# Layer 0's front in another order on every engine: statistics between the projection halves, first keys amid the modulation, pooling in parts

## What was changed

Nothing is added to or taken from the arithmetic. Instructions change places in the lists of PE, DVE and ACT, up to the end of the front; POOL's and SP's lists stay as they are.

- Block 0: the 16 key and value products (`kv_a(0)`, `kv_b(0)`) move between the second and the third modulation piece. `bias_rows` comes right after the fourth piece, then the first half of `q_mm`, and only then the closing products. `x_ones(1)` moves from the head of block 0 to its end, `squares(1)` on DVE behind the copies of the shift's row.
- Blocks 1 to 3: `kv_mm` is cut into `kv_a`, `kv_b`, `kv_close`, and `q_mm` into halves. The four `q_stat` of the block before stand between the key parts, the four `k_stat` between the query parts and the `u_tile`s. ACT and DVE follow.
- Block 4: `q_stat` and `k_stat` alternate.
- Blocks 5 to 8: the four parts of `pool` and their `mix` stand between the key parts and the `k_stat`s.
- The "A" pieces of the attention start one unit later: 4, 16, 28, 40 and 13, 25, 37, 49.

```diff
@@ tasks
-        first = 3 if h % 2 else 12
+        first = 4 if h % 2 else 13
@@ tensor (PE)
             for k, m in enumerate(ADA_ORDER):
+                if k == 2:
+                    x_ones(0)
+                    kv_a(0)
+                    kv_b(0)
                 if k >= 2:
                     eng.wait_ge(ada_add.sem, ada_add.at(ADA_ORDER[k - 2]))
                 for j in range(4):
                     ada_mms(m, j)
-                if k == 1:
-                    x_ones(0)
-
-            for i, name in enumerate(BLK):
-                if i + 1 < len(BLK):
-                    x_ones(i + 1)
-                if name in KB_OF:
-                    kv_mm(i)
...
+            bias_rows()
+            q_mm(0, 0, False)
+            kv_close(0)
+            q_close(0, 0)
+            q_mm(0, 1)
+            rs_turn(0)
+            u_tile(0)
+            u_tile(1)
+            kv_ones(0)
+            u_tile(2)
+            q_ones(0)
+            u_tile(3)
+            x_ones(1)
+            for i in range(1, 4):
+                kb = kstat_at(i)
+                x_ones(i + 1)
+                q_stat(4 * i - 4)
+                kv_a(i)
+                q_stat(4 * i - 3)
+                kv_b(i)
+                q_stat(4 * i - 2)
+                kv_close(i)
+                q_stat(4 * i - 1)
+                rs_turn(i)
+                u_tile(4 * i)
+                u_tile(4 * i + 1)
+                kv_ones(i)
+                k_stat(kb, 0, 1)
+                q_mm(i, 0)
+                k_stat(kb, 1, 2)
+                q_mm(i, 1)
+                u_tile(4 * i + 2)
+                k_stat(kb, 2, 3)
+                q_ones(i)
+                u_tile(4 * i + 3)
+                k_stat(kb, 3, 4)
+            x_ones(5)
+            q_stat(12)
+            rs_turn(4)
+            k_stat(kstat_at(4), 0, 1)
...
+            for i in range(5, 9):
+                g, kb = i - 5, kstat_at(i)
+                x_ones(i + 1)
+                pool(g, 0)
+                kv_a(i)
+                pool(g, 1)
+                mix(g, 0)
+                kv_b(i)
+                kv_close(i)
+                k_stat(kb, 0, 1)
+                pool(g, 2)
+                mix(g, 1)
+                k_stat(kb, 1, 2)
+                kv_ones(i)
+                pool(g, 3)
+                mix(g, 2)
+                k_stat(kb, 2, 4)
+                mix(g, 3)
...
@@ vector (DVE)
             scaled(1)
-            squares(1)
             for half in range(2):
                 eng.wait_ge(b_mm.sem, b_mm.at(half))
...
+            squares(1)
+            krope(0)
+            rs_turn(0)
+            u_evac(1)
+            kv_evac(0)
+            q_evac(0)
+            u_evac(3)
+            squares(2)
+            for i in range(1, 4):
+                kb = kstat_at(i)
+                squares(i + 2)
+                q_stat(4 * i - 4)
+                q_stat(4 * i - 3)
+                q_stat(4 * i - 2)
+                krope(i)
+                q_stat(4 * i - 1)
...
@@ scalar (ACT), for i = 1 to 3
+                x_stats(i + 1)
+                q_stat(4 * i - 4)
+                q_stat(4 * i - 3)
+                q_stat(4 * i - 2)
+                kv_sq(i)
+                q_stat(4 * i - 1)
+                kr_sq(i)
```

More of the change, by code:

```diff
@@ L786, in kv_mm, with kv_b @@
                     mm(PB[1], w[:, c, 0:128], x[:, c, :], c == 0, False)
+            def kv_b(i):
+                x, w = x_view(i)[0], weights0(i, 0)
+                prev = [j for j in range(i) if BLK[j] in KB_OF]
                 if i:
@@ L1119, in tensor @@
                     turn(0)
+            kv_a(9)
+            kv_b(9)
+            kv_close(9)
+            k_stat(kstat_at(9), 0, 2)
+            kv_ones(9)
+            k_stat(kstat_at(9), 2, 4)
             eng.wait_ge(mx_ev.sem, mx_ev.at(3, 3))
@@ new lines, in vector @@
+            squares(6)
+            q_stat(12)
+            rs_turn(4)
+            k_stat(kstat_at(4), 0, 1)
+            q_stat(13)
+            k_stat(kstat_at(4), 1, 2)
+            q_stat(14)
+            q_stat(15)
+            k_stat(kstat_at(4), 2, 4)
+            for i in range(5, 9):
+                g, kb = i - 5, kstat_at(i)
+                if i < 8:
+                    squares(i + 2)
+                if kb == 3:
+                    eng.wait_ge(cr_in.sem, cr_in.at())
+                    t = eng.tensor_scalar(out=KR[LO, blk(3)], in0=rden_c[LO, :], scalar1=V_GK[LO, :], scalar2=None, op0=ALU.mult)
+                    t.then_inc(k_t.sem, k_t.up("c"))
+                pool(g, 0)
+                pool(g, 1)
+                krope(i)
+                k_stat(kb, 0, 1)
+                pool(g, 2)
+                k_stat(kb, 1, 2)
+                kv_evac(i)
+                pool(g, 3)
+                k_stat(kb, 2, 4)
@@ L1659, in vector @@
                     turn(0)
+            krope(9)
+            k_stat(kstat_at(9), 0, 2)
+            kv_evac(9)
+            k_stat(kstat_at(9), 2, 4)
             for task in PRO[:5]:
@@ L1987, in scalar @@
                         wg1_s.sem, wg1_s.up(half, c))
[L1988 to L2015 removed]
+            kv_sq(0)
@@ new lines, in scalar @@
+            kr_sq(0)
+            q_sq(0, 0)
+            q_sq(0, 1)
+            u_evac(0)
+            kv_rs(0)
+            u_evac(2)
+            q_rs(0)
+            x_stats(1)
+            for i in range(1, 4):
+                kb = kstat_at(i)
+                x_stats(i + 1)
[5 more added lines that the diff above has]
+                kr_sq(i)
+                u_evac(4 * i)
+                kv_rs(i)
+                k_stat(kb, 0, 1)
+                q_sq(i, 0)
+                k_stat(kb, 1, 2)
+                q_sq(i, 1)
+                u_evac(4 * i + 2)
+                k_stat(kb, 2, 3)
+                q_rs(i)
+                k_stat(kb, 3, 4)
@@ L2018, in scalar @@
                     close(0)
+            kv_sq(9)
+            kr_sq(9)
+            k_stat(kstat_at(9), 0, 2)
+            kv_rs(9)
+            k_stat(kstat_at(9), 2, 4)
             for task in PRO[:5]:
```

298 lines of the change are left out of this document (128 added, 170 removed).

## The program it belongs to

```python
def modulate(x, norm_w, shift, scale):
    return rms_norm(x, norm_w) * (1 + scale) + shift

def mla_split(h, w_in, q_lora_norm, kv_lora_norm, w_q_up, mla_q_norm):
    a_in, q_lat, kv_lat, k_rope = jnp.split(h @ w_in, SPLIT0, axis=-1)
    q = (rms_norm(q_lat, q_lora_norm) @ w_q_up).reshape(B, S, MLA_HEADS, MLA_QK)
    q = rms_norm(q, mla_q_norm)
    ckv = rms_norm(kv_lat, kv_lora_norm)
    return a_in, q, ckv, k_rope
```

## Where the time went without the edit

| | |
|---|---|
| median of 3 runs (lowest, highest) | 2226.49 us (2224.99, 2226.70) |
| the profiled execution: time | 2228.0 us |
| its span on the slowest core (core 6) | 2226.4 us |
| spans of the eight cores | 2197.3 to 2226.4 us |
| busy on core 6: PE, DVE, ACT, POOL | 1949.6, 1277.3, 1078.4, 406.8 us |
| first attention scores on core 6 | 357.07 us |

### One profiled run, no edit

The page is one execution under the profiler, slowest core; times in us unless marked ns, Lnnn a source line. Parts: engine busy times, 40 slices in busy tenths (PEclk is TensorE's granted clock), DMA queues, the critical chain, the costliest instruction groups (busy, mean ns, idle before and its releaser), DMA issues.

```text
span 2226.4 us, 32098 instructions; the slowest of 8 cores (2197.3 to 2226.4 us)
## 1 busy us (share of the span) xinstructions
PE 1949.6 (88%) x9628; PEld 869.8 (39%) x9628; DVE 1277.3 (57%) x1853; ACT 1078.4 (48%) x1442; POOL 406.8 (18%) x361
## 2 busy tenths in 40 slices
PE   1787876899899999889999998599998898899998
PEld 0233432243434333444444443344444333344443
DVE  1334344554555552736666668467777756456657
ACT  3244345688888896521111114478778844121120
POOL 2301224242433301610000003200000006000000
PEclk9887687999999999999999999799999969999999
DMA  9541103175757442032222225322213150342233
GB/s 187 102 79 24 27 15 80 45 132 98 128 101 116 90 152 38 1 57 38 39 38 39 39 38 142 58 61 55 53 48 67 37 153 1 57 76 39 39 57 114
DMA packets 108322, 153.61 MB, mean 69 GB/s; under 512 B 14208, under 2 KB 70464, under 8 KB 106624
## 3 DMA queue, kind: packets, MB, share of 16 engines
q0 software_dynamic: 72224, 82.38, 24.6%
q1 hardware_dynamic: 35936, 69.19, 9.6%
HBM read 216.58 MB, written 17.33 MB: 105 GB/s over the span
## 4 chain that ended last, share of the span: by engine, by line
PE 75%; DVE 7%; issue 6%; ACT 5%; DMA 3%; POOL 1%; another core or an unknown queue 1%; DVEq 0%; ACTq 0%; SPq 0%; POOLq 0%
PE psum L684 75%; DMA x_b<-xall 2%; DVE x L1353 2%; DMA w<-w_mlp 1%; DVE tmp_m L1353 1%; ACT E L1802 1%; ACT sstat L1802 1%; DVE rot L1353 1%; DVE KT L1353 1%; DVE ssk L1431 1%; POOL h_mlp L2164 0%; DVE KTL L1353 0%; DVE PL L1356 0%; POOL sq L2144 0%
## 5 line engine op out<-in xcount | busy, mean ns | idle before, releaser
L684 PE MATMUL psum<-h_mlp,w 128*128 128x512 bf16 (+1 forms) x2240 | 510.7, 384 | 26.0 <-DMA w<-w_mlp 12.5
L1802 ACT ACTIVATE PT<-psum 128x1024 bf16<-128x1024 f32 (+1 forms) x440 | 422.1, 987 | 86.0 <-PE psum L684 79.6
L1802 ACT ACTIVATE relu<-psum 128x512 f32<-128x512 f32 (+1 forms) x224 | 131.5, 589 | 536.9 <-PE psum L684 526.2
L684 PE MATMUL psum<-act,w 128*128 128x512 bf16 (+1 forms) x1792 | 383.3, 376 | 8.2 <-DVE xT L1353 8.2
L684 PEld LDWEIGHTS psum<-h_mlp,w 128*128 128x128 bf16 x2240 | 221.1, 100 | 288.5 <-issue 51.6
L1356 DVE TENSOR_TENSOR act<-relu 128x512 bf16<-128x512 f32 (+1 forms) x224 | 152.7, 685 | 241.4 <-ACT relu L1802 241.4
L684 PE MATMUL psum<-QT,KT 96*128 96x512 bf16 (+2 forms) x896 | 256.1, 368 | 25.7 <-issue 14.7
L684 PEld LDWEIGHTS psum<-act,w 128*128 128x128 bf16 x1792 | 175.5, 98 | 213.8 <-issue 10.0
L684 PE MATMUL psum<-PT,Vh 128*128 128x512 bf16 (+2 forms) x896 | 256.1, 368 | 0.6 <-ACT PT L1802 0.6
L1353 DVE SCALAR_TENSOR_TENSOR xT<-psum,mods,xT 128x512 f32<-128x512 f32 (+1 forms) x288 | 207.4, 733 | 31.8 <-PE psum L684 8.9
L1353 DVE SCALAR_TENSOR_TENSOR x<-psum,mods,x 128x512 f32<-128x512 f32 x216 | 159.3, 749 | 34.4 <-PE psum L684 14.9
(11 more groups left out here) (182 smaller groups left out, 2189.7 us busy)
## 6 DMA issues: line engine op xcount, KB each, us to landing
w<-w_mlp POOLq DMA_DIRECT2D x32, 1024.0 KB, 12.6
w<-w_ada POOLq DMA_DIRECT2D x24, 1024.0 KB, 12.6
x_b<-xall POOLq DMA_DIRECT2D x9, 1024.0 KB, 15.4
T<-rbt SPq DMA_DIRECT2D x16, 512.0 KB, 3.5
RA<-scr_k SPq DMA_DIRECT2D x40, 192.0 KB, 4.4
xT<-xall SPq DMA_DIRECT2D x3, 2048.0 KB, 17.6
x<-scr_x SPq DMA_DIRECT2D x3, 2048.0 KB, 26.0
RB<-scr_k SPq DMA_DIRECT2D x40, 128.0 KB, 5.2
```

Source lines behind the costliest of these rows:

```text
L684: return eng.matmul(out, lhsT=lhsT, rhs=rhs, start=start, stop=stop)
L1802: return eng.activation(out=out, in_=in_, func=func, scale=scale)
```

## Timing with the edit

New time over old: 0.9665, so faster.

The changed kernel takes 2153.25 us as the median of all five runs. The ratio is 0.9665, 95% interval 0.9651 to 0.9678: 3.35% faster. The profiled execution took 2150.0 us, 78.0 less than the one of before; 70.2 were forecast, 2157 us with 2135 to 2198 as the range.

The account below looks back on a forecast made before the run. The front was taken to be bound by PE's own work, its waits and the low clock after them. Gains of 18 + 17.5 + 4 + 18.7 + 12 = 70.2 us off 2228.0 gave 2157 us for the median, range 2135 to 2198.

Parts of the forecast that it names:

- Block 0: Front up to x_ones(2): key products under the modulation's waits and an earlier block 2 load gain 18 us, bounds 11.4 to 21.
- Blocks 1 to 3: Front: statistics spread between dense parts instead of sparse tails gain 17.5 us, bounds 6 to 23.8.
- Block 4: Front: alternating statistics, paced by ACT and DVE, take 11.5 us with hand-overs, a gain of 4, bounds 1 to 6.
- Blocks 5 to 8: Front's pooling blocks: key products between pooling parts cover the copies, a gain of 18.7 us, bounds 0 to 31.
- I take 19.5 a block: Blocks 5 to 8: assumed 19.5 us per block, nearer to full speed because the gaps shrink.
- the clock stays low: Rival, pooling: the clock stays low, its 18.7 us gain and some 8 of blocks 1 to 3 vanish, 2184 us; chance 0.20.
- The rival of the late transfer: Block 0: block 2's transfer comes no earlier, sharing engines with band and weights; 6.6 us less gain, 2163 us; chance 0.05.
- Attention: Attention's "A" pieces one unit later avoid waiting on DVE: 12 of 15.1 us idle time gained, bounds 4 to 15.
- The round trip: Rival: statistics pairs stay bound by PE, ACT and DVE in turn; blocks 1 to 8 keep their length, 2196 us; chance 0.10.
- DVE's squares: Rival: DVE's squares run behind POOL's in all seven blocks, PE uncovered, 19.5 us more, 2177 us; chance 0.06.
- Half speed throughout: Rival: many small waits keep TensorE at 1.2 GHz through blocks 1 to 8, 2260 us, slower than before; chance 0.05.

Follow-up runs that it names:

- E2: Changed kernel with blocks 5 to 8 back in the old order on PE, DVE and ACT, pooling parts in a row: 2172.8 us.
- E5: E2 with fifteen more products of 128x512 on TensorE in each of blocks 5 to 8, their sums unread: 2158.7 us.
- E4: Changed kernel with block 0 alone in the old order: 2158.8 us.
- E6: Changed kernel with block 2's load issued earlier on POOL, and the band's load put later on SP's list: 2145.8 us.
- E11: Changed kernel with block 2's load early, x_ones(1) early in block 0, and x_ones(i+1) late in blocks 5 to 8: 2136.0 us.
- E3: Changed kernel with blocks 1 to 4 in the old order, all statistics at the block's end: two times, 2172.3 and 2187.7 us.
- E1: Kernel before the change with only attention's "A" pieces one unit later: 2208.9 us.
- E9: Changed kernel with 28 more products of 128x512 on TensorE in the gap between x_ones(1) and x_ones(2), sums unread: 2145.5 us.

## Afterwards

### Why the prediction was right, and where its terms were off

The direction and the time (2150 against 2157) came out, and most of the waits that the change was to close are closed. The sizes of the terms came out less well, and the errors partly cancel. The terms below compare the two slowest cores, as the prediction did. Over all eight cores, by the same starts, block 0 gained 15.2, blocks 1 to 3 15.5, block 4 3.2 and blocks 5 to 8 29.3 us (medians), where 18, 17.5, 4 and 18.7 were forecast: three terms too large and one much too small.

**Blocks 5 to 8: 18.7 forecast, 25.0 measured.** This is the largest miss and most of the 7.8 us between sum and result. The step that failed is "I take 19.5 a block". 19.5 to 20.0 is what a block in the old row takes at 1.00 (E2, E5). The change has both the clock, nearly, and the cover: its blocks take 18.0, 20.2, 16.6 and 16.9 us from start to start, less the 3.7 of the statistics' turn, 17.9 on average. The prediction left the clock open ("isn't shown by any row"); E5 shows that here extra work on PE alone brings it back, and prices it: at least 13.4 of 24.1 us. The rival "the clock stays low" came true only in places, at 202.95 for one. E2 is not a price for it, as its order is the old one; no run has the new order at the low clock.

**Block 0: 18 forecast, 19.2 by the start of x_ones(2) on the slowest cores, 15.2 by its start over eight cores, and 11 to 12 by its end (E4).** That 19.2 looks like a hit is luck of the core. x_ones(2) now starts on DVE's half of the squares and waits for POOL's, at half speed, so its end gained less than its start. The load was issued at 65.7 as forecast (66), but took 17.62 us and not 12 to 14; x_ones(2) ended at 90.2, where a start at 86 would have made 87.9. The rival of the late transfer was thus half right: over the eight cores it took 14.9 to 18.5 us. The Trainium skill, page "DMA: Bandwidth & Descriptors", section "Issuing engines are not separate DMA queues", has transfers of all issuers share 16 engines; E6 and E11 agree, where the load, issued before weights and band, took 8.4 to 12.5 us. They moved it ahead of both at once, so which of the two delays it is not shown.

**Blocks 1 to 3: 17.5 forecast, 16.8 measured** (by the ends of the sums 20.5 over eight cores, and 23 lost again in E3). 83.3 us against 82.6, but partly by luck: block 1, behind the gap, took 32.4 where 29.9 were reckoned, blocks 2 and 3 26.8 and 24.1 instead of 26.9 and 25.8. The waits before the pairs are 0.57, 1.52 and 0.62 us a block, where 1.1 was reckoned.

**Block 4: 4 forecast, 2.4 measured.** 13.2 us and not 11.5: the pairs still wait 2.04 and 0.93 us for ACT's squares, and behind the second wait PE works at half speed (1.44 us at 175.28 for a pair that takes 0.81, 2.97 at 176.51 for eight products that take 1.90). These 1.7 us are as much as the miss. The prediction had the hand-overs in its 11.5, and no fall of the clock.

**Attention: 12 forecast, 14.3 measured**, all of the idle time but 0.8. E1 confirms it on the old front. ACT's burst behind a piece was taken to give a part back; it gave almost none.

**The other rivals.** The round trip did not stay the bound: E3 is what that looks like. DVE's squares did lose to POOL's in four of nine cases (2.99 to 3.60 us), and twice PE waited for a copy that stood behind them on DVE, 1.55 us at 189.49 and 0.81 at 212.04. The cores bear this out: the 0.81 stands on the five cores where DVE's squares took 1.62 to 3.81 us in that block, and on none of the three where they took 1.23. So this rival cost at most 2.4 us, not 19.5. The Trainium skill, page "SBUF — State Buffer", section "Who interferes with whom", says that the first of the two holds the other until its end; the trace agrees: POOL's squares take 3.60 us first and 4.64 behind DVE's, DVE's 1.22 first and up to 3.60 behind POOL's. Half speed throughout was never near: over blocks 1 to 3 the clock was 0.95 to 1.00 on the eight cores.

**Slips in the sums.** The prediction says that it counts 0.5 us a block for DVE's squares among the waits, but its 3.3 holds only the other 1.1 a block. Its lower bound for block 0 comes to 11.7 and not 11.4, 2156.3 rounds to 2156, 2131 to 2206 are the bounds of the profiled execution, 1.5 above the median's, and the first slices of the page hold a 0.6 beside the 0.7 to 0.9. None of these changes the account.

### What to carry to other kernels

Where a stretch runs at the low clock, price it twice, with the waits closed and with the clock restored, and look for a row at either level in the same trace: the clock was the larger half here, and 60 products that nobody reads bought some 14 us of it back. Before pricing a load that is issued earlier, ask what else is in flight at that time, and after removing a wait ask which buffer the waiting engine writes: E6 moved the wait from the transfer to the buffer, and only E11 removed both. Read a gain from all cores, not from the slowest core of either profile.

### What was not expected of the hardware

More work made it faster: with fifteen more products in each block, stretches that E2 ran at a granted clock of 0.50 ran at 1.00 in E5. And a filled gap helped only the products right behind it (E9): further on, eight products took 3.48 us at 95.48 with no wait over 0.98 us in the 18 us ahead of them, and 3.08 at 89.47 in E11, where there was no gap at all. On other cores of the same runs the same place ran at 1.90; core 5 of E9 has the same three waits ahead of it (0.98, 0.95, 0.57) and is one of them, so the waits alone don't decide it. The cause was not found.
